# A two-layer hybrid encoder trunk, rebuilt in 512-token blocks with a token-major residual and DMA transposes

## The chip, the cores and the metric

The program runs on the eight cores of one Trainium2 chip, one sequence of the batch on each; the cores share nothing but the memory. The time is device microseconds of the slowest core.

## The reference: what is computed

Per core x is 2048 tokens by 1024 channels. Layer 0 and layer 1 have the same frame and different mixers:

```python
h   = rmsnorm(x, w0);  mix = concat(mixer_a(h), mixer_b(h)) @ w_out
x   = x + rmsnorm(mix, w1)
h   = rmsnorm(x, w2)
x   = x + rmsnorm(square(relu(h @ w_up)) @ w_down, w3)      # w_up 1024x4096, w_down 4096x1024
```

- Layer 0 projects h to 3096 columns. Half A is gated linear attention (GLA): 4 heads, a decayed state per chunk of 64 tokens, a norm per head and a silu gate. Half B is forgetting attention (FoX): 8 heads of 64, causal softmax with the bias cum[q] - cum[k] of a cumulative log gate.
- Layer 1 projects h to 2560 columns. Half C is chunked attention: 8 heads of 64, the own chunk and 8 chunks before it, with a relative-position bias. Half D is a recurrent branch: a causal convolution of width 4, two block-diagonal gates, a linear recurrence over the tokens (RG-LRU), times a gelu gate.

## The kernel before, in words

Everything on the chip is channel-major: `xT` (float32), `hT` and `mixT` (bf16) each hold all 2048 tokens, 8 tiles of 128 channels. x is loaded, transposed on TensorE in float32 (L378) and, at the end, transposed back (L1228) and stored.

The program goes stage by stage over all tokens: pre-norm and GLA with its projections, FoX head pair by head pair, output projection, MLP of layer 0, pre-norm of layer 1, chunked attention, RG-LRU, output projection, MLP of layer 1. Tokens come in four groups (n) of 512.

- A norm squares 8 tiles on ScalarE (L410, L430), adds them over channels by a matmul with ones (L399, L436), takes the logarithm and the exponential, and multiplies on VectorE (L424; L452 and L455 for the residual).
- FoX: per head pair the projections of a group are emitted ahead of the attention of the group before it. Per head a key tile gives scores (L938, with a mask matmul L943 on the diagonal), one exponential (L945) and one product (L954); three score banks rotate, and each head of a pair has an output bank of its own. A head ends with logarithm, exponential (L967, L968) and a multiply (L969). The cumulative gate goes into row 64 of the query operand by a DMA per head and group (L908).
- Chunked attention (from L1055) takes 128 queries at a time: up to five key tiles, each with a matmul that adds the bias (L1074), two exponentials, five products (L1092).
- The MLP works on 512 tokens: 256 matmuls up (L557), relu on ScalarE and square on VectorE (L561, L563), 256 down (L579).
- Weights are float32 in memory; GpSimd's queue converts each 1024x512 tile once to bf16 in a scratch (L330), the first ones at the start, the rest after the early loads have landed. SyncE loads tiles of 1 MB from the scratch into three buffers (L345).

The class Sched records each operation with what it reads and writes, in one list per engine in the order of the calls; an engine runs its list in order and waits on semaphores. SyncE's list holds all loads and stores, so one that waits holds up those behind it.

## Time and profile before

| | before |
|---|---|
| three runs, median (lowest to highest) | 2369.78 us (2366.83 to 2473.82) |
| profiled execution, slowest core's span | 2372.7 us |
| the other cores of that execution | 2357.2 to 2371.7 us |
| TensorE busy | 1888.4 us (80%) |
| ScalarE busy | 1061.8 us (45%) |
| VectorE busy | 730.3 us (31%) |
| granted TensorE clock, mean | 0.885 |
| memory traffic by DMA | 231.62 MB |

The profiled execution is 2.9 us above the median of the runs. A busy share is an average over stages with different limits; a matmul's own duration contains its pipeline, so rates are taken from runs of many matmuls. The granted clock is a share of 2.4 GHz, and its two levels are 0.5 and 1. "L557" is line 557 of the kernel.

### The profile page before, as it was taken

The numbers are of one execution on the slowest core, as the hardware profiler recorded it, in microseconds if no ns is written. First come the engines' busy times: TensorE is split into PE (matmuls) and PEld (weight loads), VectorE is DVE, ScalarE is ACT, GpSimd is POOL, SyncE is SP. The second block draws the span as 40 slices with busy tenths as digits, with TensorE's granted clock in tenths as the row PEclk, the third lists the DMA queues.
The fourth block names the chain that finished last, engine by engine and source line by source line (L and its number), as shares of the span: only waits on it lengthen the run. The fifth ranks groups of instructions, "written<-read, shape, count | busy, mean of one in ns | idle before, by whom it ended". The sixth has DMA issues, their size and how long they took to land.

```text
span 2372.7 us, 30546 instructions; the slowest of 8 cores (2357.2 to 2372.7 us)
## 1 busy us (share of the span) xinstructions
PE 1888.4 (80%) x10256; PEld 902.1 (38%) x10256; DVE 730.3 (31%) x1010; ACT 1061.8 (45%) x1944; POOL 74.1 (3%) x88
## 2 busy tenths in 40 slices
PE   5286658677889699999998387875559899999995
PEld 4033323223333244444443166662223344444443
DVE  1134651101113430505041711115655412323223
ACT  3064537475776332323132266667876323232312
POOL 0000000000000000000000300000000000000000
PEclk6597778778889799999999599998769999999998
DMA  9799999994012244344333000010012333333344
GB/s 182 66 109 140 107 119 105 105 105 53 1 54 89 72 153 142 125 142 142 142 142 142 1 1 2 2 54 1 1 48 111 126 124 144 133 150 125 142 154 148
DMA packets 85225, 231.62 MB, mean 98 GB/s; under 512 B 10561, under 2 KB 61010, under 8 KB 65362
## 3 DMA queue, kind: packets, MB, share of 16 engines
q1 hardware_dynamic: 31506, 179.54, 22.5%
q0 software_dynamic: 53568, 50.13, 20.3%
q8 instruction: 87, 1.43, 0.2%
q14 instruction: 64, 0.52, 0.1%
HBM read 271.35 MB, written 57.72 MB: 139 GB/s over the span
## 4 chain that ended last, share of the span: by engine, by line
PE 68%; ACT 11%; DMA 7%; DVE 6%; issue 5%; SPq 1%; another core or an unknown queue 1%; POOL 1%; ACTq 0%; DVEq 0%; POOLq 0%
PE bank L579 19%; PE bank L557 19%; PE bank L475 5%; DMA arena<-mixT 4%; PE bank L954 4%; PE bank L938 2%; PE bank L1092 2%; PE bank L899 2%; DMA arena<-x 2%; PE bank L399 1%; PE bank L1043 1%; ACT sqt L410 1%; PE bank L1030 1%; PE bank L735 1%; PE bank L1069 1%
## 5 line engine op out<-in xcount | busy, mean ns | idle before, releaser
L557 PE MATMUL bank<-hT,wbuf 128*128 128x512 bf16 x2048 | 447.3, 381 | 27.8 <-DMA wbuf<-wsb 21.9
L579 PE MATMUL bank<-mixT,wbuf 128*128 128x512 bf16 x2048 | 453.0, 383 | 0.0
L563 DVE TENSOR_TENSOR mixT<-ftmp 128x512 bf16<-128x512 f32 x256 | 177.0, 692 | 598.6 <-PE bank L557 544.5
L557 PEld LDWEIGHTS bank<-hT,wbuf 128*128 128x128 bf16 x2048 | 201.2, 98 | 271.5 <-issue 33.8
L579 PEld LDWEIGHTS bank<-mixT,wbuf 128*128 128x128 bf16 x2048 | 202.2, 99 | 245.0 <-issue 9.5
L561 ACT ACTIVATE ftmp<-bank 128x512 f32<-128x512 f32 x256 | 153.0, 598 | 316.1 <-PE bank L557 246.4
L430 ACT ACTIVATE sqt<-bank 128x512 bf16<-128x512 f32 x128 | 76.4, 597 | 450.1 <-PE bank L579 359.4
L945 ACT ACTIVATE arena<-bank,ncum_p 128x512 bf16<-128x512 f32 (+1 forms) x320 | 178.3, 630 | 57.5 <-PE bank L943 38.4
L954 PE MATMUL bank<-arena 128*128 128x512 bf16 (+1 forms) x320 | 133.5, 425 | 46.9 <-ACT arena L945 21.4
L938 PE MATMUL bank<-arena 65*128 65x512 bf16 (+1 forms) x320 | 125.0, 421 | 42.9 <-DMA arena<-mixT 42.9
L475 PE MATMUL bank<-mixT,wbuf 128*128 128x512 bf16 x512 | 126.8, 395 | 3.2 <-ACT arena L432 3.2
L452 DVE TENSOR_TENSOR arena<-arena 128x2048 f32<-128x2048 f32 x32 | 74.0, 2312 | 155.3 <-ACT arena L445 155.3
L424 DVE SCALAR_TENSOR_TENSOR hT<-xT,nw_sb,rstd 128x512 bf16<-128x512 f32 x128 | 93.8, 805 | 73.6 <-ACT rstd L417 71.6
L969 DVE TENSOR_TENSOR mixT<-bank,ftmp 64x512 bf16<-64x512 f32 x32 | 22.0, 689 | 297.9 <-ACT ftmp L968 216.1
L399 PE MATMUL bank<-sqt,cb 128*128 128x512 bf16 x128 | 59.7, 491 | 55.0 <-ACT sqt L410 36.4
L410 ACT ACTIVATE sqt<-xT 128x512 bf16<-128x512 f32 x112 | 66.0, 622 | 70.8 <-PE bank L399 67.3
L432 ACT ACTIVATE arena<-bank,nw_sb 128x512 f32<-128x512 f32 x128 | 87.6, 684 | 2.9 <-DVE dummyt L308 2.9
L954 PEld LDWEIGHTS bank<-arena 128*128 128x128 bf16 x320 | 34.6, 108 | 137.3 <-issue 134.9
L1102 DVE TENSOR_TENSOR mixT<-bank,ftmp 64x512 bf16<-64x512 f32 x32 | 22.0, 689 | 189.3 <-PE bank L1030 110.7
L1092 PE MATMUL bank<-arena 128*128 128x128 bf16 x560 | 53.5, 223 | 31.9 <-ACT arena L1081 31.1
L1069 PE MATMUL bank<-arena 128*128 128x128 bf16 x560 | 78.5, 223 | 0.0
L1074 PE MATMUL bank<-arena,cb 128*128 128x128 bf16 x560 | 78.4, 223 | 0.0
(167 smaller groups left out, 2069.2 us busy)
## 6 DMA issues: line engine op xcount, KB each, us to landing
wbuf<-wsb SPq DMA_DIRECT2D x154, 1024.0 KB, 5.9
wsb<-w_up POOLq DMA_DIRECT2D x16, 1024.0 KB, 45.0
wsb<-w_dn POOLq DMA_DIRECT2D x16, 1024.0 KB, 38.9
wsb<-w_in POOLq DMA_DIRECT2D x10, 1024.0 KB, 38.7
arena<-x SPq DMA_DIRECT2D x16, 512.0 KB, 13.0
out<-arena SPq DMA_DIRECT2D x16, 512.0 KB, 7.2
wsb<-w_out POOLq DMA_DIRECT2D x4, 1024.0 KB, 36.6
wsb<-w_in POOLq DMA_DIRECT2D x2, 512.0 KB, 35.0
```

Of the source, the lines that this page charges most:

```text
L410: S.act(lambda e, src=src, sq=sq: e.activation(out=sqt[sq][:], in_=src, func=AF.Square), r=[src_res_fn(c)], w=[R_sq[sq]])
L424: S.dve(lambda e, c=c: e.scalar_tensor_tensor(out=hT[:, c, blk], in0=xT[:, c, blk], scalar=nwcol(l, j, c), in1=rstd[slot][:], op0=ALU.mult ...
L475: S.pe(lambda e, bk=bk, slot=slot, c=c, m4=m4: e.matmul(banks[bk][:, :], lhsT=wbuf[slot][:, c, m4 * 128:(m4 + 1) * 128], rhs=mixT[:, c, bl ...
L557: S.pe(lambda e, bk=bk, slot=slot, c=c, f4=f4: e.matmul(banks[bk][:, :], lhsT=wbuf[slot][:, c, f4 * 128:(f4 + 1) * 128], rhs=hT[:, c, blk] ...
L561: S.act(lambda e, bk=bk: e.activation(out=rl[bk], in_=banks[bk][:, :], func=AF.Relu), r=[R_bank[bk]], w=[R_rl[bk]])
L563: S.dve(lambda e, bk=bk, f=f: e.tensor_tensor(out=uT[:, f, :], in0=rl[bk], in1=rl[bk], op=ALU.mult), r=[R_rl[bk]], w=[R_u[f]])
L579: S.pe(lambda e, bk=bk, slot=slot, f8=f8, f=f, m4=m4, fg=fg: e.matmul(banks[bk][:, :], lhsT=wbuf[slot][:, f8, m4 * 128:(m4 + 1) * 128], rh ...
L938: S.pe(lambda e: e.matmul(banks[sbk][:, c0:512], lhsT=ka[0:65, hl, kt * 128:(kt + 1) * 128], rhs=qa[0:65, hl, qs + c0:qs + 512], start=Tru ...
L945: S.act(lambda e: e.activation(out=PT[sb_i][:, c0:512], in_=banks[sbk][:, c0:512], func=AF.Exp, scale=0.125, bias=ncum[:, kt, hd:hd + 1]), ...
L954: S.pe(lambda e: e.matmul(banks[obk][:, c0:512], lhsT=va[:, kt, hl, :], rhs=PT[sb_i][:, c0:512], start=(kt == 0), stop=(kt == nkt - 1)), r ...
L1069: S.pe(lambda e, bk=bk, col=col, kt=kt: e.matmul(banks[bk][:, col:col + 128], lhsT=kT2[:, kt * 128:(kt + 1) * 128], rhs=qT2[:, hl, qsl], s ...
L1092: S.pe(lambda e, kt=kt, idx=idx, ii=ii, last=(idx == 4): e.matmul(banks[obk][:, jq4 * 128:(jq4 + 1) * 128], lhsT=va[:, kt, hl, :], rhs=PT5 ...
```

## The change

Most of the program is rewritten; sizes, precisions and the mathematics of the mixers stay. What it does:

- The residual is token-major and lives in memory (x, `x1s`, `x2s`), one tile of 128 tokens by 1024 channels at a time in three buffers `xr`. A norm is a square with a row sum on ScalarE, two operations on a column, one multiply on VectorE, and a DMA transpose from SyncE into the channel-major bf16 operand (`hTA` for the mixer, `hTM` for the MLP).
- The output projection and the down projection of the MLP are turned round (tokens on the partitions of the result), so that their norms need no matmul and no transpose.
- Work goes by block: `A0(n)` or `A1(n)` is the whole mixer of 512 tokens including its output projection, `M(l, n)` the MLP of the same tokens. The loop at the end emits A of a block and then M of it, and so on over the four blocks of layer 0 and of layer 1.
- Four PSUM banks belong to A and four to M. `Banks.get` gives the bank that was taken longest ago. Chunked attention takes 512 queries against one key tile at a time; the constant part of its bias is the bias of the exponential.
- Small chains (`chains`) are emitted a step at a time between the steps of A and M: pre-norm of the next block during attention, the residual and norm after an output projection or an MLP.
- Weights come in halves of 512 KB into six slots, in an order recorded by a first pass; the conversion of all tiles is issued at the start in that order. `S.pool` now means GpSimd.

```diff
+class Banks:
+    def get(self, hold=False):
+        for b in self.order:
+            if b not in self.held:
+                break
...
+        self.order.remove(b)
+        self.order.append(b)
+        if hold:
+            self.held.add(b)
+        return b
...
+            def norm_tail(i, t, wi, hT, R_hT):
+                S.act(lambda e: e.activation(out=hx[h][:, :], in_=xr[i][:, :], func=AF.Square, accum_out=st2[:, 0:1]), ...
+                rstd_ops(st2, R_st)
+                S.dve(lambda e: e.scalar_tensor_tensor(out=hx[h][:, :], in0=xr[i][:, :], scalar=st2[:, 0:1], in1=wbc[wi][:, :], ...
+                S.dma(lambda e: e.dma_start_transpose(out=hT[:, :, t * 128:(t + 1) * 128], in_=hx[h][:, :]),
+                      r=[res("hx", h)], w=[R_hT[t]])
...
+            def prenorm_a(l, n):
+                for t in range(4):
+                    src, Rs = xsrc(l, 4 * n + t)
+                    i = xload(src, Rs)
+                    yield from norm_tail(i, t, 0, hTA, R_hTA)
...
+            def post_a(l, n, t, pb, i):
+                y = pA[:, pb * 512:pb * 512 + 1024]
+                S.act(lambda e: e.activation(out=junk, in_=y, func=AF.Square, accum_out=st2[:, 0:1]), ...
+                rstd_ops(st2, R_st)
+                S.dve(lambda e: e.scalar_tensor_tensor(out=y, in0=y, scalar=st2[:, 0:1], in1=wbc[1][:, :], ...
+                S.dve(lambda e: e.tensor_tensor(out=xr[i][:, :], in0=xr[i][:, :], in1=y, op=ALU.add), r=Rb, w=[res("xr", i)])
+                A.free(pb)
+                A.free(pb + 1)
+                S.dma(lambda e: e.dma_start(out=x1_d[l, tt * 128:(tt + 1) * 128, :], in_=xr[i][:, :]), ...
+                yield from norm_tail(i, t, 2, hTM, R_hTM)
...
+            def out_proj(l, n):
+                for t in range(4):
+                    pb = A.pair()
+                    i = xload(src, Rs)
+                    ...    # 16 matmuls of tile t, both halves of the columns
+                    chains.append(post_a(l, n, t, pb, i))
+                    while A.held and t < 3 and len(A.held) > 2:
+                        tick()
...
+            def A0(n):
+                S.dve(lambda e: e.memset(qgz[:, :, :], 0.0), w=[R_qgz])
+                S.dve(lambda e: e.memset(Kf[n][64:65, :, :], 1.0), w=[R_K[n]])
+                b = A.get()
+                for c in range(8):
+                    S.pe(lambda e: e.matmul(bA(b)[0:48, :], lhsT=af[:, c, :], rhs=hTA[:, c, :], ...
+                S.dve(lambda e: e.tensor_copy(out=a_aug[0:16, :], in_=bA(b)[32:48, :]), r=[RA[b]], w=[R_aaug])
+                chains.append(f_chain(n, b))
...
+                for i in range(len(steps) + 2):      # steps: (head, key tile), all heads in one list
+                    if i < len(steps):
+                        c += qk(i)                   # score bank: A.get(); exponential into PT[i % 3]
+                    if i >= 2:
+                        c += pv(i - 2)               # first tile of a head: A.get(hold=True); last: finish_head, A.free
+                    yield c
+                yield from out_proj(0, n)
...
+            def post_m1(l, n, t, st2, R_st):
+                i = xload(x1_d[l, tt * 128:(tt + 1) * 128, :], R_x1[l][tt])
+                ...    # square, norm factor; then three operations on VectorE into xr[i]
+                dst = x2_d if l == 0 else out_d
+                S.dma(lambda e: e.dma_start(out=dst[tt * 128:(tt + 1) * 128, :], in_=xr[i][:, :]), ...
...
+            while ai < 8 or mi < 8:
+                if mi < 8 and mi < ai and (ai >= 8 or True):
+                    ...    # next step of M(*seqM[mi]); before its first step all four hTM transposes are emitted
+                else:
+                    ...    # next step of A0 or A1; before its first step all four hTA transposes are emitted
+                tick()
```

## Rows read from the trace of the kernel before

**Rows 1.** The page: span, and busy time and share of each engine.

```profile
span 2372.7 us, 30546 instructions; the slowest of 8 cores (2357.2 to 2372.7 us)
...
PE 1888.4 (80%) x10256; PEld 902.1 (38%) x10256; DVE 730.3 (31%) x1010; ACT 1061.8 (45%) x1944; POOL 74.1 (3%) x88
```

**Rows 2.** Windows by stage: length, busy time of each engine, clock, DMA share, GB/s.

```profile
0.00:102.00 102.00, 33.52 (x136) 24.51 (x136) 14.08 (x23) 17.92 (x29) 5.30 (x10) 0.59 0.86 127
...
327.00:718.00 391.00, 296.64 (x1542) 127.77 (x1542) 52.00 (x72) 249.54 (x451) 18.38 (x22) 0.80 0.63 72
...
806.00:1303.00 497.00, 469.05 (x2107) 207.49 (x2107) 134.59 (x166) 137.19 (x233) 10.65 (x18) 0.97 0.42 143
1303.00:1358.00 55.00, 19.75 (x45) 4.91 (x45) 46.69 (x56) 13.72 (x25) 19.90 (x15) 0.56 0.00 0
1358.00:1603.00 245.00, 196.58 (x2427) 152.11 (x2427) 30.81 (x46) 161.31 (x371) 0.00 (x0) 0.96 0.04 14
1603.00:1768.00 165.00, 92.60 (x310) 35.54 (x310) 105.05 (x164) 127.61 (x168) 0.00 (x0) 0.78 0.04 13
...
2333.00:2372.70 39.70, 16.52 (x122) 14.14 (x120) 20.11 (x21) 10.12 (x18) 0.00 (x0) 0.81 0.60 212
```

**Rows 3.** The chain of waits: start, length, what; one up projection of 512 tokens.

```profile
936.81 55.29 PE bank L557 x256
```

**Rows 4.** Timeline of forgetting attention: start, length, engine, line, count, idle before.

```profile
677.34 6.55 ACT L945 ACTIVATE arena<-bank,ncum_p 128x512 bf16<-128x512 f32 x12
...
684.41 0.59 ACT L967 ACTIVATE ftmp<-bank 64x512 f32<-64x512 f32 x1 [0.51 <-PE bank L954]
685.10 0.63 ACT L968 ACTIVATE ftmp<-ftmp 64x512 f32<-64x512 f32 x1
...
686.10 0.68 DVE L969 TENSOR_TENSOR mixT<-bank,ftmp 64x512 bf16<-64x512 f32 x1 [10.05 <-ACT ftmp L968]
...
689.48 0.69 ACT L945 ACTIVATE arena<-bank,ncum_p 128x512 bf16<-128x512 f32 x1
...
690.33 0.69 ACT L945 ACTIVATE arena<-bank,ncum_p 128x512 bf16<-128x512 f32 x1 [0.17 <-PE bank L938]
```

**Rows 5.** Windows in forgetting attention and at the MLP's start; columns as in rows 2.

```profile
594.00:612.00 18.00, 14.15 (x56) 4.87 (x56) 1.38 (x2) 15.81 (x29) 0.00 (x0) 0.84 0.00 0
658.00:671.00 13.00, 10.32 (x38) 4.04 (x39) 0.68 (x1) 10.48 (x19) 0.00 (x0) 0.61 0.00 0
...
813.00:818.00 5.00, 4.36 (x11) 1.67 (x12) 0.00 (x0) 0.60 (x1) 0.51 (x1) 0.50 0.98 316
818.00:823.00 5.00, 5.00 (x25) 2.25 (x24) 2.08 (x3) 1.20 (x2) 0.85 (x2) 1.00 0.14 39
```

**Rows 6.** SyncE's own waits: total us, times, longest us.

```profile
SPq L155 <- DMA arena<-mixT: 100.6, 16, 14.2
```

**Rows 7.** DMA issues by line: count, KB each, median us from issue to landing.

```profile
wbuf<-wsb SPq DMA_DIRECT2D x154, 1024.0 KB, 5.9
...
arena<-x SPq DMA_DIRECT2D x16, 512.0 KB, 13.0
...
arena<-mixT SPq DMA_DIRECT2D x32, 1.0 KB, 7.5
...
arena<-cw SPq DMA_DIRECT2D x1, 8.0 KB, 2.4
```

**Rows 8.** Groups of instructions by line: busy us, mean ns, idle before and releasers.

```profile
L452 DVE TENSOR_TENSOR arena<-arena 128x2048 f32<-128x2048 f32 x32 | 74.0, 2312 | 155.3 <-ACT arena L445 155.3
L430 ACT ACTIVATE sqt<-bank 128x512 bf16<-128x512 f32 x128 | 76.4, 597 | 450.1 <-PE bank L579 359.4 <-PE bank L475 50.3 <-PE bank L436 40.3
...
L1169 DVE SCALAR_TENSOR_TENSOR arena<-arena 128x512 f32<-128x512 f32 x48 | 36.1, 751 | 5.0
...
L889 DVE MEMSET arena<- 1x4096 bf16 x1 | 3.5, 3472 | 0.9 <-PE bank L914 0.9
```

**Rows 9.** Timeline of GpSimd's queue: one conversion, with the wait before its issue.

```profile
316.72 0.83 POOL L330 DMA_DIRECT2D wsb<-w_in  x1 [9.10 <-DMA wsb<-w_dn]
```

More of the change, by code:

```diff
@@ L41, in __init__, with overlay @@
         self.rs = []
+        self.al = []
+def overlay(first, second):
+    for a in first:
+        a.al.extend(second)
+    for b in second:
+        b.al.extend(first)
 class Op:
-    __slots__ = ("eng", "fn", "deps", "signal", "tick", "dma", "dsem", "dval", "prev_dval")
+    __slots__ = ("eng", "fn", "deps", "signal", "tick", "dma", "dsem", "dval", "prev_dval", "pos")
     def __init__(self, eng, fn, dma):
@@ L196, in emit, with __init__, view, claim @@
                 block.sync(lambda e: run("sp", e))
-ARENA_BYTES = 42 * 1024
-def build_program(stop_after=99):
+AR_BYTES = 73728
+NSLOT = 6
+NXR = 3
+LAG = 0.12
+class Region:
+    def __init__(self, tensor):
+        self.t = tensor
+        self.res = []
+    def view(self, off, shape_free, dt, parts=128):
+        n = 1
+        for s in shape_free:
+            n *= s
+        nbytes = n * (4 if dt == F32 else 2)
+        assert off % 32 == 0 and off + nbytes <= AR_BYTES, (off, nbytes)
+        v = self.t[0:parts, off // 2:(off + nbytes) // 2]
+        if dt == F32:
+            v = v.bitcast(F32)
+        if len(shape_free) == 2:
+            v = v.rearrange("p (a b) -> p a b", a=shape_free[0])
+        elif len(shape_free) == 3:
+            v = v.rearrange("p (a b c) -> p a b c", a=shape_free[0], b=shape_free[1])
+        return v
+    def claim(self, off, nbytes, group):
+        r = Res()
+        for (o, nb, g, x) in self.res:
+            if g != group and o < off + nbytes and off < o + nb:
+                overlay([r], [x])
+        self.res.append((off, nbytes, group, r))
+        return r
@@ new lines, with __init__, pair, free @@
+class Banks:
+    def __init__(self):
+        self.order = [0, 1, 2, 3]
+        self.held = set()
+    def get(self, hold=False):
[3 more added lines that the diff above has]
+        else:
+            raise AssertionError("no bank")
+        self.order.remove(b)
[3 more added lines that the diff above has]
+        return b
+    def pair(self):
+        free = [p for p in ((0, 1), (2, 3)) if p[0] not in self.held and p[1] not in self.held]
+        p = min(free, key=lambda q: max(self.order.index(q[0]), self.order.index(q[1])))
+        for b in p:
+            self.order.remove(b)
+            self.order.append(b)
+        return p[0]
+    def free(self, b):
+        self.held.discard(b)
@@ new lines, with __init__, pump, get @@
+class Weights:
+    def __init__(self, order, issue):
+        self.plan = order
+        self.issue = issue
+        self.log = []
+        self.slots = [None] * NSLOT
+        self.nxt = 0
+        self.lru = list(range(NSLOT))
+    def pump(self):
+        if self.plan is None:
+            return
+        while self.nxt < len(self.plan):
+            free = [i for i in self.lru if self.slots[i] is None]
+            if not free:
+                return
+            i = free[0]
+            self.lru.remove(i)
+            self.lru.append(i)
+            key = self.plan[self.nxt]
+            self.nxt += 1
+            self.slots[i] = [key, False]
+            self.issue(i, key)
+    def get(self, key):
+        self.log.append(key)
+        if self.plan is None:
+            return 0
+        for i in range(NSLOT):
+            s = self.slots[i]
+            if s is not None and s[0] == key and not s[1]:
+                s[1] = True
+                return i
+        raise AssertionError(("weight not loaded", key, self.slots))
+    def release(self, i):
+        if self.plan is None:
+            return
+        self.slots[i] = None
+        self.pump()
@@ L248, in build_program @@
[L248 to L256 removed]
+        xr = [sb("xr%d" % i, [128, D], F32) for i in range(NXR)]
@@ new lines, in late_wbc @@
+            def late_wbc(wait, loads):
+                for _ in range(wait):
+                    yield
+                for i, row in loads:
+                    load_wbc(i, row)
+            chains.append(prenorm_a(0, 0))
+            tick()
+            init0()
+            W.pump()
+            drain()
+            init1()
+            seqA = [(0, n) for n in range(4)] + [(1, n) for n in range(4)]
+            seqM = list(seqA)
+            ga = gm = None
+            ai = mi = 0
+            da = dm = 0.0
@@ L1243, in build_program @@
+            drain()
+            return W.log, tot
+        plan, totals = None, None
+        for p in range(3):
+            S = Sched(nc)
+            plan2, totals = emit_all(S, plan if p == 2 else None, totals)
+            plan = plan2
         S.emit()
```

1762 lines of the change are left out of this document (807 added, 955 removed).

## The prediction

> **What bounds the kernel now.** I read the page's busy shares first, then the span cut into stages, then the chain of waits, then short stretches of the timeline. TensorE is busy 1888.4 of 2372.7 us [rows 1], but the stages differ [rows 2]. The MLP of layer 0 runs at clock 0.97 with TensorE busy 469 of 497 us, so it is TensorE-bound, and the second has the same loops. Forgetting attention with its projections (327 to 718 us) has clock 0.80 and ScalarE busy 250 of 391 us. The RG-LRU stage (1603 to 1768) and the two ends of the program (102 and 39.7 us) are chains, and so is the pre-norm ahead of layer 1 (55 us at clock 0.56). In the MLP 256 matmuls take 55.29 us, 0.216 us each [rows 3]; I call that a unit (512 columns at the full clock).
>
> Inside attention ScalarE sets the pace at the full clock: 12 exponentials, 9 of them wide, take 6.55 us, so 0.58 us for a wide key tile and about 1.6 us for the four diagonal ones; at the lower clock (1.2 GHz) TensorE is late and the exponentials stand 0.85 us apart [rows 4]. The clock falls in such stretches (0.84 and 0.61 in two of them), and after the wait ahead of the MLP TensorE ran 5 us at 0.50, with 11 matmuls (25 in the 5 us after), so some 2.3 us are lost at each restart [rows 5]. The row copies of the cumulative gate cost SyncE 100.6 us of waits, one after the other [rows 6].
>
> **The sum, stage by stage.** Block n of a layer is now A (mixer) and then M (MLP), on TensorE in that order; nothing of one stands beside the other except small chains.
>
> MLP: 512 units a block, 110.6 us, with no norm statistics between; 8 x 111 = 888. The two MLPs of before took 497 us in layer 0 alone [rows 2]; this is a gain of some 85 us in all.
>
> Projections of layer 0: 200 units are 43 us, the small GLA matmuls some 6 (estimate from their column counts). In blocks 1 to 3 a wait comes first. The last residual of M needs a fourth x buffer where there are three, so its x1 load waits for a store to land: load, three VectorE operations, store, load, operations, some 13 us after M's last matmul with 3 to 4 us for each 512 KB (a quiet 1024 KB load took 5.9 [rows 7]). VectorE then has the block's two memsets, 1.8 and 3.5 us (the one-partition one of before took 3.47 [rows 8]), the gate copy and a scan. TensorE reaches the GLA gate 3.5 us after M and stands until about 20. So 52 us for block 0 and 67 for the others: 253.
>
> Forgetting attention: per head 2.3n + 1.6 us of exponentials at the full clock, 3.4n + 2.6 at the half. The end of a head is new: the bank allocator gives the next score the bank that was just freed, so TensorE stands until logarithm, exponential and multiply are through. By the rows of before that is 0.69 + 0.63, 0.37 to VectorE, 0.68, and a score matmul: 3.0 us, where 1.85 lay between the heads of before [rows 4]. Full clock all along gives 258 us over 32 head-blocks, half clock 352. TensorE's full-clock work is 28% of the time for n = 0 and 56% for n = 3, less than in the stretches of [rows 5]; I take half the speed for n = 0, and 8.7, 11.2 and 13.2 us a head for the others: 312. The pre-norm of the next block adds ScalarE work here, 4 x 1.45 us a block (a 512-wide square took 0.597 us [rows 8], 1024 about 1.05, and two small operations): 23. Together 335, bounds 281 and 375. The 100 us of row copies go: eight independent copies, issued under the query projection.
>
> Projections of layer 1: 160 units are 35 us, but the convolution is on VectorE (three operations of 0.751 us and three smaller a chunk [rows 8]) and starts at those 13 us; four chunks of about 5 us put the last gate at 32, and 11 projection groups (19 us) follow: 53 us, block 0 with its bias load and memsets 64: 223. The 165 us RG-LRU stage [rows 2] disappears into this.
>
> Chunk attention: eight exponentials a head and block, of 128 to 512 queries against one key tile; 2.8 us of exponentials at the pace above, 3.0 for the head's end, 0.3 for the small memsets that stand between exponential and product. 6.1 us a head at the full clock, 8.4 at the half; I take 7.8, for block 0 6.0: 234, with pre-norm 251. Bounds 201 and 268. Before, 245 us held the projections too [rows 2].
>
> Output projection and handover: 64 units in four tiles; tile 2 waits for the bank pair of tile 0, so 15.4 us. M needs all four transposed tiles. Behind the last matmul come square, two small operations, two VectorE operations of 1024 columns (1.25 us by the 2312 ns of 2048 [rows 8]), square, two small ones, one more, some 8.4 us, and the DMA transpose. No transpose by DMA is in the trace. The nearest small landing took 2.4 us, a 512 KB x load under load 13.0 [rows 7]; I take 4, nearest to the quiet rows, since the queue is mostly quiet there: 12.4 us, times 8 with the projection 222.
>
> The Trainium skill says (Advanced Engine Details and Errata, X-Bar Transpose (TRN2)) that on TRN2 transposing DMAs run as fast as regular ones; no row here shows it, and a sum by it would be some 10 us lower.
>
> Restarts at the low clock: 8 handovers, 7 starts of A behind M, 8 output projections behind attention, 23 x 2.3 = 53. Conversion of the weights: one tile each 9.9 us [rows 9], 47 tiles, with nothing in front of them now, so the DMA engines are full to about 700 us. M of block 0 waits little (24 tiles are through near 350 us, about when it ends), but loads, copies and transposes of the first two blocks land as in the 7.5 and 13.0 us rows [rows 7]: 50, between 20 and 100. Start: SyncE stands at the third converted tile before the transposes, then three x loads one after the other; 105 us (102 before [rows 2]), between 80 and 125. Tail 18 us for 39.7. The 55 us pre-norm stage goes to nothing.
>
> 888 + 253 + 335 + 223 + 251 + 222 + 53 + 50 + 105 + 18 = **2398 us**, against this execution's span of 2372.7; its median of the runs is 2369.8, so nothing is added. A measurement of this kernel tells 2% from no change. Forecast: **2400 us**, no change within that, own range 2330 to 2470.
>
> **Rivals.** *Faster: the clock holds.* If the 43 us of dense projections ahead of each attention and the 111 us of M keep TensorE at the full clock, attention falls to its lower bounds (-104), restarts mostly vanish (-40), and the wait behind M is half (-25): 2230. For it: 0.96 in chunk attention before [rows 2]. Against: that stage was dense with narrow matmuls, 0.61 and 0.84 in the open ones [rows 5].
>
> *Slower: the transposes are the queue of the handover.* All four of a block go through one queue. Their inputs stand ready about 10, 14, 18 and 20 us behind the first tile; one after the other at 10 us each the last lands at 50 instead of 24: 8 x 25 = 200 us, 2600. It decides from about 5 us each. For it: 13.0 us landings [rows 7]; against: the queue is quiet after 700 us. The Trainium skill (the same page, DGE: Hardware vs Software) rates the hardware path, which SyncE uses, as the less efficient for transposes; no row here shows that.
>
> *Slower: the low clock spreads.* If TensorE starts each A at 1.2 GHz and the VectorE waits keep it there, attention goes to its upper bounds (+57) and a third of the 310 us of projections is paid twice (+100): 2550. For it 0.56 and 0.78 in the chains of [rows 2].
>
> **Chances.** Forecast 0.46, clock holds 0.30, transposes 0.12, low clock 0.12. The forecast's range splits about 0.02 faster, 0.26 same, 0.18 slower; the first rival is nearly all faster, the others nearly all slower but for 0.04 inside. Faster 0.31, same 0.31, slower 0.38. The range reaches into both sides, 2220 to 2580.
>
> **What would show it.** Right: eight idle stretches of TensorE of 12 to 14 us between output projection and MLP, ended by a transpose; MLP blocks of 111 us at clock near 1; three microseconds between the heads with the score matmul released by the multiply; clock 0.55 to 0.8 in attention; some 17 us of TensorE idle at the start of A in blocks 1 to 3, ended by VectorE. Wrong: handovers above 20 us, transposes landing one behind the other, an MLP of block 0 that waits for conversion over 30 us, or attention at clock above 0.9.

## The result, and the profile after

The changed kernel takes 2811.2 us (four runs, 2804.49 to 2818.95), 1.186 times the kernel before (interval 1.183 to 1.190) on the same chip. The forecast was 2400 us and no change, its range 2220 to 2580: the time lies above both. Of every kernel here only the runs that nothing disturbed are compared, so a median may stand on one to four runs.

The page of the changed kernel: the header, TensorE's and ScalarE's busy time, the DMA engines' busy share in 40 slices, and the chain of waits by engine.

```profile
span 2802.9 us, 26835 instructions; the slowest of 8 cores (2774.9 to 2802.9 us)
PE 1765.2 (63%) x7647; PEld 780.5 (28%) x7800; DVE 779.9 (28%) x1203; ACT 939.8 (34%) x1875; POOL 42.7 (2%) x55
DMA  9999999992154320444213452445325631554154
PE 50%; DMA 19%; DVE 11%; ACT 9%; issue 7%; SPq 3%; DVEq 0%; ACTq 0%; POOL 0%; POOLq 0%
```

Against [rows 1] TensorE, ScalarE and VectorE together have less to do than before (VectorE by itself has 50 us more), and the span is 430 us longer: the time is in waits. DMA alone is 19% of the chain, and the DMA engines are full for the first nine slices, to about 630 us.

The span by stage (columns as in [rows 2]): the start, mixer block 0 with its handover, mixer block 1, MLP 1, mixer block 2, and the first mixer block of layer 1.

```profile
0.00:166.00 166.00, 0.02 (x1) 0.05 (x2) 15.59 (x18) 7.80 (x19) 16.15 (x23) 1.00 1.04 133
166.00:450.00 284.00, 94.34 (x440) 43.18 (x448) 57.91 (x91) 68.72 (x140) 18.65 (x23) 0.65 1.08 147
...
557.00:805.00 248.00, 128.43 (x536) 55.16 (x544) 71.66 (x105) 94.95 (x192) 2.52 (x3) 0.71 0.49 113
805.00:918.00 113.00, 112.22 (x504) 50.62 (x515) 25.68 (x37) 24.11 (x48) 0.00 (x0) 0.98 0.44 142
918.00:1162.00 244.00, 138.55 (x566) 57.05 (x576) 70.81 (x104) 111.97 (x217) 0.00 (x0) 0.75 0.30 90
...
1646.00:1823.00 177.00, 84.66 (x347) 37.33 (x353) 76.31 (x105) 74.50 (x156) 0.00 (x0) 0.74 0.43 131
```

Read the first two numbers of a row against each other. An MLP block is what it was meant to be: TensorE busy 112 of 113 us at clock 0.98, over half of the DMA engines' time free. A mixer block is not: block 0 has TensorE busy 94 of 284 us, block 2 139 of 244, and no other engine comes near the length either. Something there stands between engines.

**A load in ScalarE's list.** The first of three fences is ScalarE's timeline in the forgetting attention of block 2 (start, length, engine, line, what, and in brackets the idle time before and what ended it). L881 is an exponential, L494 the Square of the next block's pre-norm.

```profile
1015.29 1.24 ACT L881 ACTIVATE ar<-pA,ncum 128x512 bf16<-128x512 f32 x2
1023.89 1.06 ACT L494 ACTIVATE hx<-xr 128x1024 bf16<-128x1024 f32 x1 [7.35 <-DMA xr<-x]
...
1033.25 1.06 ACT L494 ACTIVATE hx<-xr 128x1024 bf16<-128x1024 f32 x1 [4.40 <-DMA xr<-x]
...
1042.29 1.06 ACT L494 ACTIVATE hx<-xr 128x1024 bf16<-128x1024 f32 x1 [4.89 <-DMA xr<-x]
```

The same stretch in SP's list (L478 loads an x tile, L503 transposes the normed tile):

```profile
1017.75 1.63 SPq L478 DMA_DIRECT2D xr<-x  x1
1027.46 1.28 SPq L503 DMA_TRANSPOSE hTA<-hx  x1
1028.85 0.51 SPq L478 DMA_DIRECT2D xr<-x  x1
```

Each load is issued only behind the transpose of the tile before it. ScalarE reaches the Square while that load is only being issued, or before, and stands until the tile is there, 4.4 to 7.4 us, while TensorE's products (L895) wait for exponentials that stand behind the Square in the list. Over the whole kernel, two of ScalarE's waits and one of TensorE's (total us, times, longest; the first row has the start in it too; L487 is the small operation of the norm behind the Square):

```profile
ACT hx L494 <- DMA xr<-x: 237.0, 15, 76.0
ACT hx L494 <- DMA xr<-x2s: 63.2, 16, 8.8
PE pA L895 <- ACT stats L487: 85.5, 11, 18.0
```

**A head's end**, the answer to the last rows of [rows 4]: logarithm, reciprocal, multiply, and the next score matmul behind the multiply.

```profile
1061.48 0.59 ACT L772 ACTIVATE ftmp<-pA 64x512 f32<-64x512 f32 x1
1062.16 0.63 ACT L773 ACTIVATE ftmp<-ftmp 64x512 f32<-64x512 f32 x1
1062.96 0.69 DVE L774 TENSOR_TENSOR mix<-pA,ftmp 64x512 bf16<-64x512 f32 x1 [5.46 <-ACT ftmp L773]
1063.91 0.58 PE L877 MATMUL pA<-ar 65*128 65x512 bf16 x1 [3.18 <-DVE mix L774]
```

This is the 3 us seam that the prediction derived from the bank allocator. TensorE's waits show that the same allocator does it at a second place, which the prediction had not priced: the projections (L588) that run beside the GLA's output norm (L742).

```profile
PE pA L877 <- DVE mix L774: 147.7, 28, 23.3
PE pA L1096 <- DVE mix L774: 104.2, 28, 9.0
PE pA L588 <- DVE ftmp L742: 46.3, 12, 5.1
```

**The start and the first handover.** The chain of waits at the start (start, length, what):

```profile
18.73 41.54 DMA wsb<-w_in
...
69.71 18.13 DMA xr<-x
...
91.19 2.06 SPq L503
...
118.64 25.37 DMA xr<-x
...
147.46 18.38 DMA hTA<-hx
```

SP stands at converted weights until 60 us; then three tiles of 512 KB (the second, at 93 us, is left out) take 18 to 25 us each, one after the other (L503 is a transpose, whose issue held SP for 2.06 us). Here are the first three of SP's four transposes ahead of MLP 0 (while weights are converted), and then the first and the last of the four ahead of MLP 2:

```profile
373.67 7.10 SPq L503 DMA_TRANSPOSE hTM<-hx  x1
384.20 11.99 SPq L503 DMA_TRANSPOSE hTM<-hx  x1
402.35 18.95 SPq L503 DMA_TRANSPOSE hTM<-hx  x1
...
1139.78 1.23 SPq L503 DMA_TRANSPOSE hTM<-hx  x1
...
1158.78 1.23 SPq L503 DMA_TRANSPOSE hTM<-hx  x1
```

The length is that of the issue alone. In the quiet it is mostly 1.23 us, in the first handover 7 to 19. Full DMA engines alone do not make it long: as far as the landings are recorded, seven transposes were issued under the conversion when no other DMA of SP was under way, and they held SP for 1.7 to 2.9 us; the five that were issued while loads, stores or transposes of SP were still under way held it for 7.1 to 18.95. The medians from issue to landing, answers to [rows 7]; `ar<-ar` are the row copies that [rows 6] waited for:

```profile
xr<-x1s SPq DMA_DIRECT2D x32, 512.0 KB, 6.7
...
hTA<-hx SPq DMA_TRANSPOSE x32, 3.1
ar<-ar SPq DMA_DIRECT2D x32, 1.0 KB, 1.7
hTM<-hx SPq DMA_TRANSPOSE x32, 4.7
```

**Where an MLP ends and the next mixer begins**, in the chain of waits behind MLP 1, whose last matmul was at 918 us: the load of the fourth residual tile, two memsets, then the gate copy (L784) that TensorE (L659) waits for.

```profile
927.14 5.86 DMA xr<-x1s
...
935.01 1.76 DVE ar L778
...
937.69 3.47 DVE ar L779
...
941.19 0.69 DVE ar L784
...
942.02 0.59 PE pA L659 x2
```

The table sets the stages beside the sum. Stages are measured between the first and last starts of their matmul lines on the slowest core, added over the blocks; what the forecast had as 53 us for restarts and 50 for the full DMA engines lies inside the measured stages. The three columns on the right belong to experiments below.

| stage, us | forecast | changed | x tiles early | 6 conversions | four repairs, 6 conversions |
|---|---|---|---|---|---|
| start | 105 | 166 | 167 | 114 | 86 |
| projections, layer 0 | 253 | 385 | 405 | 365 | 287 |
| forgetting attention | 335 | 452 | 338 | 402 | 284 |
| projections, layer 1 | 223 | 247 | 248 | 252 | 237 |
| chunk attention | 251 | 293 | 252 | 291 | 217 |
| output projection | 123 | 164 | 169 | 165 | 172 |
| handover | 99 | 178 | 172 | 122 | 123 |
| MLP | 888 | 902 | 903 | 902 | 903 |

### The profile page after: what moved, and what is told of

Read it like the earlier page. It is cut to its first block, busy times and chain, and to the rows that moved or that the text cites. A ratio compares the mean times of both kernels' runs of the same rounds, so it can differ in the third digit from the quotient of the medians.

```text
span 2802.9 us, 26835 instructions; the slowest of 8 cores (2774.9 to 2802.9 us)
## 1 busy us (share of the span) xinstructions
PE 1765.2 (63%) x7647; PEld 780.5 (28%) x7800; DVE 779.9 (28%) x1203; ACT 939.8 (34%) x1875; POOL 42.7 (2%) x55
## 4 chain that ended last, share of the span: by engine, by line
PE 50%; DMA 19%; DVE 11%; ACT 9%; issue 7%; SPq 3%; DVEq 0%; ACTq 0%; POOL 0%; POOLq 0%
PE pM L1177 16%; PE pM L1197 15%; DMA xr<-x 6%; PE pA L588 6%; DMA xr<-x1s 4%; PE pA L595 3%; DMA xr<-x2s 3%; SPq L503 3%; PE pA L895 3%; PE pA L877 3%; DMA hTM<-hx 2%; ACT hx L494 1%; DMA wsb<-w_in 1%; DVE hx L499 1%; DVE mix L774 1%
## 5 line engine op out<-in xcount | busy, mean ns | idle before, releaser
L1177 PE MATMUL pM<-hTM,wr 128*128 128x512 bf16 x2008 | 456.3, 388 | 178.4 <-DMA hTM<-hx 174.7
L1197 PE MATMUL pM<-wr,uT 128*128 128x512 bf16 x2007 | 441.0, 379 | 2.1
L1177 PEld LDWEIGHTS pM<-hTM,wr 128*128 128x128 bf16 x2048 | 203.4, 100 | 431.3 <-issue 200.5
L1182 ACT ACTIVATE rl<-pM 128x512 f32<-128x512 f32 x256 | 152.8, 597 | 382.8 <-PE pM L1177 381.8
L588 PE MATMUL pA<-hTA,wr 128*128 128x512 bf16 x935 | 247.9, 420 | 48.1 <-DVE ftmp L742 46.3
L1183 DVE TENSOR_TENSOR uT<-rl 128x512 bf16<-128x512 f32 x256 | 176.8, 692 | 354.1 <-ACT rl L1182 353.9
L1197 PEld LDWEIGHTS pM<-wr,uT 128*128 128x128 bf16 x2048 | 200.4, 98 | 241.6
L877 PE MATMUL pA<-ar 65*128 65x512 bf16 (+1 forms) x320 | 148.8, 470 | 152.5 <-DVE mix L774 147.7
L881 ACT ACTIVATE ar<-pA,ncum 128x512 bf16<-128x512 f32 (+1 forms) x320 | 186.2, 623 | 73.3 <-PE pA L877 50.6
L494 ACT ACTIVATE hx<-xr 128x1024 bf16<-128x1024 f32 x64 | 67.6, 1056 | 420.4 <-DMA xr<-x 237.0
L895 PE MATMUL pA<-ar 128*128 128x512 bf16 (+3 forms) x306 | 142.7, 467 | 90.0 <-ACT stats L487 85.5
L1096 PE MATMUL pA<-ar 128*128 128x384 bf16 (+3 forms) x221 | 89.5, 417 | 108.3 <-DVE mix L774 104.2
L559 PE MATMUL pA<-wr,mix 128*128 128x512 bf16 x499 | 123.2, 400 | 44.3 <-DVE xr L537 33.9
L588 PEld LDWEIGHTS pA<-hTA,wr 128*128 128x128 bf16 x960 | 99.7, 106 | 176.4 <-issue 91.6
L1126 PE MATMUL pA<-ar 128*128 128x384 bf16 (+3 forms) x216 | 88.5, 421 | 46.7 <-DVE ar L1111 24.0
L595 PE MATMUL pA<-wr,hTA 128*128 128x512 bf16 x375 | 102.7, 429 | 14.4 <-DVE ftmp L742 13.5
L1146 ACT ACTIVATE rl<-pM 128x512 f32<-128x512 f32 x32 | 19.1, 597 | 199.3 <-PE pM L1197 197.1
```

Of the source, the lines that this page charges most:

```text
L559: S.pe(lambda e: e.matmul(bA(pb + h), lhsT=mix[:, c, tok], rhs=wr[sl][:, k, :], start=(c == 0), stop=(c == 7)), r=[wres[sl], res("mix", c) ...
L588: S.pe(lambda e: e.matmul(bA(b), lhsT=wt.ap(c, cols), rhs=hTA[:, c, :], start=(c == 0), stop=(c == 7)), r=[wt.r(c)] + R_hTA, w=[RA[b]])
L595: S.pe(lambda e: e.matmul(bA(b), lhsT=hTA[:, c, t * 128:(t + 1) * 128], rhs=wt.ap(c, slice(0, 512)), start=(c == 0), stop=(c == 7)), r=[wt ...
L877: S.pe(lambda e: e.matmul(bA(b)[:, c0:512], lhsT=Kf[kb][0:65, hd, kc * 128:(kc + 1) * 128], rhs=qa[0:65, hd, c0:512], start=True, stop=(no ...
L881: S.act(lambda e: e.activation(out=PT[pi][:, c0:512], in_=bA(b)[:, c0:512], func=AF.Exp, scale=0.125, bias=ncum[:, kt, hd:hd + 1]), r=[RA[ ...
L895: S.pe(lambda e: e.matmul(bA(ob)[:, c0:512], lhsT=va, rhs=PT[pi][:, c0:512], start=(kt == 0), stop=(kt == nkt - 1)), r=[R_V[kt // 4], R_PT ...
```

## The experiments

All start from the changed kernel (2811 us) unless it says otherwise. **First, one suspected cause at a time.**

**x tiles early.**

```diff
+            def pre_loads(l, n):
+                return [xload(*xsrc(l, 4 * n + t)) for t in range(3)]
...
-            def prenorm_a(l, n):
+            def prenorm_a(l, n, sl=None):
...
-                    i = xload(src, Rs)
                     yield
-                    yield from norm_tail(i, t, 0, hTA, R_hTA)
+                    yield from norm_tail(sl[t], t, 0, hTA, R_hTA)
+                    if t == 0 and len(sl) == 3:
+                        sl.append(xload(*xsrc(l, 4 * n + 3)))
...
+                sl = pre_loads(*pre)
                 wt = WT("fq")
```

> Edit: in all eight mixer blocks the first three x tiles of the next block's pre-norm are loaded one projection before the attention (ahead of fq, or of cv), the fourth as soon as the first tile's scaling has been issued; the norms themselves stay among the exponentials. Theory S (ScalarE's in-order list stops at each pre-norm Square until its x tile has landed, and the attention's exponentials stand behind it): the changed kernel's trace has 71 us of such waits in block 0's attention, 17 and 20 in blocks 1 and 2, 22 in block 3 and 41 in the second layer, 171 together; with the tiles there in time nearly all of it comes back, 2811 goes to 2640 to 2700, and ScalarE's wait for an x load in the attentions falls under 20 us. Rival T (the transposes, or SP's list with them, set the pace, and the Square only shows it): the waits move from the Square to the scaling or to the transposes, and the time stays within 25 us of 2811. Rival C (block 0 is held by the conversion's DMA traffic, whatever is loaded when): only the 100 us of the later blocks can come back, 2710 to 2750.

Measured 2668.9 us, 142 less. ScalarE's waits for an x load over this whole kernel:

```profile
ACT hx L497 <- DMA xr<-x: 127.4, 3, 77.5
```

These three are the start's, where the changed kernel has 128.8 us in three. Of its other 108 us of the first row above, and of the second row, nothing is left. On TensorE the wait for the exponentials behind the Square falls from 85.5 us to this:

```profile
PE pA L905 <- ACT stats L490: 6.5, 6, 2.8
```

The waits at the heads' ends fall with it, from 147.7 and 104.2 us to 107.9 and 88.1; the three together give 135 of the 142 us.

Forgetting attention falls from 89.6, 112.4 and 133.0 us in blocks 1 to 3 to 72.1, 92.1 and 115.9, chunk attention in blocks 4 to 6 by 11 to 15 us: 96 us from blocks 1 to 6. Block 0's attention goes from 117 to 58 us, but its projections and those of block 1 take 11 us each more. Theory S holds. Rival T falls, since the transposes are all still there. Rival C falls for the attention and not for the rest: the handover of block 0 still takes 68 us.

**The start's order.**

```diff
-            chains.append(prenorm_a(0, 0))
+            chains.append(prenorm_a(0, 0, pre_loads(0, 0)))
             tick()
             init0()
-            W.pump()
             drain()
+            W.pump()
```

> Edit: at the start three x tiles are loaded at once, and the whole first pre-norm stands ahead of the first weight loads in SP's list (in the changed kernel the x loads of tiles 1 to 3 stand behind weight loads that wait for the conversion until 61 us, and then come one after the other at 18 to 25 us each). Theory S (order in SP's list and one load at a time): the first projection starts at 80 to 110 us instead of 166, and the time falls by 50 to 80 us, to 2730 to 2760. Rival C (the conversion's transfers fill the DMA engines, and what starts earlier waits for its weights): the first projection starts earlier, but TensorE then waits for converted weights by as much, and the time stays within 25 us of 2811.

Measured 2756.8 us (ratio to the kernel before 1.163, 1.158 to 1.168). The first projection starts at 83.6 us instead of 166, yet only 54 of the 82 us stay: blocks 0 and 1 moved forward into the conversion and took 9 and 23 us more. Theory S, with a third given back as rival C has it.

**Bank order.**

```diff
     def free(self, b):
         self.held.discard(b)
+        self.order.remove(b)
+        self.order.append(b)
```

> Edit: a PSUM bank that was held (a head's output, a GLA state or output) goes to the back of the list when it is freed, so that the next score or projection takes a bank whose reader is long done. Theory B (in the changed kernel the bank just freed is the oldest in the list, so it is handed out next, and TensorE waits for the head's closing Ln, Exp and multiply: 147.7 us at FoX's scores, 104.2 at the chunk attention's, 46.3 + 13.5 in the GLA part): these waits fall by half or more and the time by 80 to 200 us, to 2610 to 2730. Rival N (with one bank held and three in rotation the chain score, exponential, product sets the pace; the wait only moves to the next score): the time stays within 40 us of 2811, and the waits for the multiply turn into waits for the exponentials.

Measured 2703.9 us, 107 less. TensorE's waits in this kernel at the scores (L883) and the chunk scores (L1102), for the multiply and for exponentials:

```profile
PE pA L883 <- DVE mix L780: 41.2, 26, 2.0
PE pA L883 <- ACT ar L887: 38.7, 21, 21.7
...
PE pA L1102 <- ACT ar L1114: 32.8, 14, 5.6
...
PE pA L1102 <- DVE mix L780: 7.3, 5, 1.5
```

Theory B: 147.7 and 104.2 us become 41.2 and 7.3, and of the projections' 46.3 us for the GLA's norm nothing is left. As rival N has it for that part, 38.7 and 32.8 us come back as waits for exponentials, and the wait for those behind the Square grows from 85.5 us to 117.3, so the 203 us less waiting at the two places are worth only 107 us of time. By stage, layer 0's projections give 51 us and the two attentions 53.

**VectorE's order.**

```diff
-                S.dve(lambda e: e.memset(qgz[:, :, :], 0.0), w=[R_qgz])
-                S.dve(lambda e: e.memset(Kf[n][64:65, :, :], 1.0), w=[R_K[n]])
...
                 chains.append(f_chain(n, b))
+                S.dve(lambda e: e.memset(qgz[:, :, :], 0.0), w=[R_qgz])
+                S.dve(lambda e: e.memset(Kf[n][64:65, :, :], 1.0), w=[R_K[n]])
...
+                for _ in range(8):
+                    yield
                 S.dve(lambda e: e.scalar_tensor_tensor(out=bM(t), in0=bM(t),
```

> Edit: the MLP's closing VectorE work (which waits for loads of the residual) is emitted eight steps later, and the two memsets of a layer-0 block behind the gate copy, so that VectorE's list begins a mixer block with the copy that TensorE needs. Theory S (order in VectorE's list sets the gap between an MLP block and the next mixer block): the waits of the gate product for that copy, 79.1 us in three blocks, fall to 25 or less, those of the chunk blocks' first convolutions (62.2) by some 20, and the time by 50 to 80 us, to 2730 to 2760. Rival L (the list's order is not the bound, the later work delays the block by as much where it now stands): within 25 us of 2811.

Measured 2753.2 us (1.161, 1.155 to 1.168), 58 less. The edit also issues the load of the fourth residual tile and one load of norm weights later. Blocks 1, 2 and 3 reach their attention 28, 14 and 13 us sooner and layer 1's blocks give 14 us together, while block 0 takes 13 us more. Theory S; no run divides the gain between the memsets and the MLP's closing work.

**Now the four together, the transposes, and the sequence itself.** The first doubling of the transposes:

```diff
                 S.dma(lambda e: e.dma_start_transpose(out=hT[...], in_=hx[h][:, :]), r=[res("hx", h)], w=[R_hT[t]])
+                S.dma(lambda e: e.dma_start_transpose(out=hT[...], in_=hx[h][:, :]), r=[res("hx", h)], w=[R_hT[t]])
```

> Edit: every one of the 64 DMA transposes is issued twice, to the same place. Rival T (the transposes are what the rebuilt kernel pays for: SP's list or the DMA engines are held by them): each costs its landing once more, 32 x 3.1 + 32 x 4.7 = 250 us, and SP's list stands longer, so 150 to 300 us more than 2811. Theory S (a transpose is on the path only as the last of the four ahead of an MLP block; the pre-norm's four are needed a whole attention later): 8 handovers x 1.2 to 6 us = 10 to 50 us more, 2820 to 2860.

Measured 3058.5 us: 247 more, what rival T expected. But the edit did two things. The second copy writes what the first one writes, so SP's list waits for the first to land, ahead of the mixer and ahead of the MLP:

```profile
SPq L170 <- DMA hTA<-hx: 175.1, 32, 19.2
...
SPq L170 <- DMA hTM<-hx: 123.9, 32, 13.2
```

A repeat without that wait puts the copy into the ReLU buffer, which is idle then:

```diff
+                S.dma(lambda e: e.dma_start_transpose(out=uT[:, 0:8, t * 128:(t + 1) * 128], in_=hx[h][:, :]),
+                      r=[res("hx", h)], w=[res("uspare", t)] + [res("u", f) for f in range(8)])
```

> Edit to the changed kernel: behind each of the 64 DMA transposes stands a second one of the same tile into the ReLU buffer, which is idle then. The earlier doubling wrote the same place twice, so that SP's list stood until the first had landed (175.1 us in 32 waits of its own); this one waits for nothing. Theory S (that wait in SP's list made the 250 us, not the transposes): 64 x 1.23 us of issue, of which 4 per handover are on the path, 8 x 5 = 40 us, and some 20 under the conversion: 2820 to 2880. Rival T (the transposes themselves hold the DMA queue): 3000 or more, as before.

Measured 2939.6 us (1.239, 1.236 to 1.243), 128 more, between the two expectations. The stages divide it: 31 us at the start and 71 in block 0, where twelve spare transposes stand under the conversion, 8.5 us each; the blocks from 2 to 6 are 7 to 10 us longer, about 1 us a transpose. SP's list in the first handover of this kernel (L507 the transposes that are used, L509 the spare ones):

```profile
463.91 13.55 SPq L507 DMA_TRANSPOSE hTM<-hx  x1
477.55 13.63 SPq L509 DMA_TRANSPOSE uT<-hx  x1
```

So both were half right: a transpose is nearly free in the quiet, as S has it, and while the DMA engines are full one that follows on another holds SP, here for 6.7 to 13.7 us, as T has it.

**Interleaved.** One condition in the loop that emits the blocks:

```diff
-                if mi < 8 and mi < ai and (ai >= 8 or True):
+                if mi < 8 and mi < ai and (ai >= 8 or pm + 1 + LAG <= pa):
```

> Edit: the loop no longer emits mixer block, MLP block, mixer block in turn; a step of an MLP block is emitted whenever the next mixer block is ahead by 0.12 of a block in its share of the work, so that the two alternate on TensorE through the whole length. Nothing else changes. Theory I (in sequence the mixer's waits on ScalarE, VectorE and the loads stand open, since TensorE's list holds nothing else there): TensorE worked 1765 us of the 2803; the mixer blocks but the first took some 1466 us for about 900 of work and the MLP blocks 870 for 850, so that side by side at nine tenths they would take some 1950, with 450 for the first mixer block and 110 for the last MLP block 2300 to 2550. Rival D (side by side they get in each other's way: ReLU and squares among the exponentials, one buffer for the normed tokens, six weight slots): 2650 or more.

Measured 2576.5 us: 235 less by the order of emission alone, a little over theory I's range. TensorE's 1763 us of work lie in 2575 instead of 2803, at a mean clock of 0.86 instead of 0.83. The mixer's largest waits are still there (135.3 us at the scores, 147.7 before).

**Four repairs in sequence.** The first four edits together.

> Edit: the four edits of the first four runs together (tiles loaded early, the start's order, freed banks to the back, VectorE's order), in sequence still. Alone they gave 142, 55, 107 and 60 us against 2811. If they stand in series, as the chain of waits says, they add: 364 us, 2430 to 2480. If one hides another (the same wait at a head is counted by the bank and by the Square) or if the denser TensorE gets less clock, 2500 to 2600.

Measured 2496.2 us (1.049, 1.045 to 1.053), 315 of the 361 us that they gave one by one, 16 us above the range for "in series". Where the rest went: block 1 takes 246 us, not the 214 that VectorE's order alone gave it, with a handover of 28.8 us instead of 14 to 16. Everything before it is faster, so that it now stands in the conversion. TensorE's waits for the row copies, 2.0 us in the changed kernel, are 16.8 us here in block 0 and 21.3 in block 1.

**Interleaved and repaired**: the interleaved order with three of the edits (tiles early, start, banks).

> Edit: the interleaved order with three of the repairs (tiles loaded early, the start's order, freed banks to the back). Theory I: the start's 55 to 70 us come back in full, the other two repair waits that the other block's work now fills, so 80 to 150 us less than the interleaved order alone, 2200 to 2400. Rival D: the mixer's waits are its own in either order, so the repairs give their 300 us again.

Measured 2245.4 us, and that is 0.945 (0.940 to 0.950) of the kernel before. The repairs give 331 us here, the 303 of the three alone and some more. My theory that the other block's work would fill half of these waits falls; rival D's sum was right. The reading that fits is that one list per engine serves both blocks, so that a wait in it holds both; no run shows that by itself.

**Now the conversion.** Two kernels with six conversions, the changed one and the one with four repairs. They leave out the other 41, whose tiles are read from those six, so they compute something else with otherwise the same instructions:

```diff
             idx = len(conv)
+            if idx >= 6:
+                conv[nm] = conv[names[idx % 6]]
+                continue
             Rc = Res("wsb")
```

> Edit to the changed kernel: only the first 6 of the 47 weight tiles are converted, and every other tile's loads read one of those six, so the weights are wrong ones from the output projection on (this computes something else; all instructions but 41 conversions are the same). Theory C (the conversion's transfers, which keep the DMA engines full to about 640 us, stretch each load that stands in a chain: the first mixer block with its handover took 284 us, the second 248): the first comes to 150 to 190, the second to 215 to 235, and the time falls by 130 to 220 us, to 2590 to 2680. Rival O (only the order of the loads costs, and the DMA engines have room): under 50 us.

> Edit: the four repairs together, in sequence (2496), with only six tiles converted as in the run beside it. If conversion and repairs are separate causes, the conversion is worth here what it is in the changed kernel less the share that the early loads and the start's order have already taken: 60 to 130 us, 2365 to 2440. If the early loads already hide all of the stretched loads: under 30 us, 2465 to 2500.

Measured 2621.8 us (1.105, 1.101 to 1.109) and 2324.7 (0.980, 0.978 to 0.982): 189 and 171 us less than with all conversions. In the changed kernel it is 52 us at the start, 55 in block 0's attention, 55 in its handover and 20 in block 1's projections. Theory C. With the repairs in, 60 to 130 us were expected, which was too low: the early loads don't hide the conversion. There the first handover gives 53 us and block 1, which with the repairs begins earlier, 78. With six conversions all eight handovers are alike; TensorE's wait there in the changed kernel, and in the one with six conversions:

```profile
PE pM L1177 <- DMA hTM<-hx: 174.7, 8, 69.9
```

```profile
PE pM L1185 <- DMA hTM<-hx: 119.0, 8, 15.6
```

**The conversion kept, but moved.** Was it the bytes, or where they stand?

```diff
-            for nm in names:
+            for nm in names[:24]:
+                convert(nm)
...
                         gm = M(*seqM[mi])
+                        while late:
+                            convert(late.pop(0), R_hTM)
```

> Edit to the changed kernel (2811): the same gate. The first 24 tiles at 9.9 us keep the DMA engines full until about 240 us, where the first block's attention begins. Theory P: that attention goes from 117 to about 62 us and the handover behind it from 70 to about 15, as in the run with six conversions; the moved traffic lies beside the first MLP block (110 us, long matmul stretches) and half of the second mixer block, which stays at 240 or grows by 10 to 30: 2700 to 2740. Rival V: the second block grows by what the first gains, 2790 to 2830.

Measured 2779.4 us, some 30 less. Block 0 gains 74 (its handover 16.3 us), and block 1 loses 54: its attention takes 133 us instead of 90, with the moved conversions beside it. Both theories are in this: place matters, but here the other place was another chain of loads.

**Better versions.** The interleaved, repaired kernel with two residual tiles loaded earlier, and that with the gate:

```diff
+                            if h == 1 and fg == 3 and hf == 0:
+                                x1s = [xload(x1_d[l, (4 * n + t) * 128:(4 * n + t + 1) * 128, :], R_x1[l][4 * n + t]) for t in range(NPRE)]
```

> Edit to the repaired interleaved kernel (2245): the residual tiles 0 and 1 of an MLP block's end are loaded half a weight tile before the end instead of at it. In its trace the next MLP block's first matmuls wait 94.7 us in 27 waits for the residual's VectorE operations, which wait for those loads. Theory V: a third to a half of that comes back, 2195 to 2225. Rival N: TensorE has the other block's work there, so the wait is covered, 2235 to 2250.

> Edit to the interleaved kernel with early residual loads (2230): the conversions of layer 1's 23 weight tiles wait until the first block's normed tokens have been transposed; layer 0's 24 are issued at the start as before. Theory P (the conversion costs by standing beside the first block's chain of loads and transposes): the first handover's wait of some 25 to 70 us shrinks, 40 to 90 us less, 2140 to 2190. Rival V (the bytes cost wherever they are moved, here as waits for weights in blocks 1 and 2, which run side by side and fetch two blocks' weights): within 25 us of 2230, or slower.

Measured 2227.3 us, the best here: 0.939 (0.935 to 0.943) of the kernel before. The wait that the first edit aimed at, before and after it:

```profile
PE pM L1191 <- DVE xr L1174: 94.7, 27, 10.1
```

```profile
PE pM L1192 <- DVE xr L1175: 66.9, 21, 12.4
```

28 us of waiting went, 18 us of time came, just between the two expectations. The gate gave nothing: 2242 and 2249 us, some 18 us slower, as rival V had it.

## Why the prediction was wrong

**Right, by its own steps.** The MLP (888 forecast; 902 with the restart in front of each, clock 0.98). The restart: 11 matmuls in the first 5 us after a handover (clock 0.50) and 22 in the next, close to the 11 and 25 of [rows 5]. Transposes in the quiet: 4 us taken, 3.07 for the last one ahead of MLP 2. The handover in the quiet: 12.4 forecast, 14.2 to 16.0 in seven blocks. The wait behind an MLP: forecast to last until about 20 us and to be ended by VectorE's copy; behind MLP 1 the copy was through at 24 us, and TensorE stood there 20 us in blocks 2 and 3, 39 in block 1. The pace of attention: with the x loads out of the way blocks 1 to 3 take 72, 92 and 116 us against a forecast of 75, 95 and 111, and chunk attention 252 in sum against 251. The clock in attention, forecast at 0.55 to 0.8, was 0.51 in block 0 and 0.62 to 0.72 in the others. The row copies are gone as a cost in the changed kernel: TensorE waits 2.0 us for them.

The Trainium skill says that on TRN2 transposing DMAs run as fast as regular ones (Advanced Engine Details and Errata, X-Bar Transpose (TRN2)). In the quiet a transpose of 256 KB landed in 3.07 us beside 4.1 us, the median, for a residual store of 512 KB: not far apart, but no run here has a plain copy of the same size on the same way, so the equal rate is not shown.

**The step that failed first**: "The pre-norm of the next block adds ScalarE work here, 4 x 1.45 us a block (...): 23". It costed the instructions and not their input. The Square's x tile is loaded four times a block, each load behind the transpose before it, and while ScalarE waits for it no exponential passes. That is 142 us, 96 of them in blocks 1 to 6 where nothing is being converted. The prediction had asked of each added wait who is queued behind it, and did not ask it of this one, since it saw a norm and not a load.

**The term that was mis-sized**: 50 us for the conversion, "between 20 and 100". It is 189, by the run that leaves out 41 of the 47. The prediction took the longer landings of [rows 7] for "the first two blocks" and did not count how many stand one behind the other: three at the start (18, 19 and 25 us), four in block 0's attention, four transposes in its handover. There the rival "the transposes are the queue of the handover" happened as described, ten and more microseconds each, one after the other: 70 us instead of 15. It happened in one block and not in eight, so the rival's 200 us were wrong as well. In block 0's attention the two causes overlap: its 117 us become 58 with the x tiles early, 62 with six conversions, and 36 with six conversions and all four repairs.

**Smaller misses.** Layer 0's projections in blocks 2 and 3 take 96 us, not 67: the freed bank that is handed out next, seen at the heads and not at the GLA's output norm, is 13.5 us a block, and the closing VectorE work of the MLP with the memsets another 13.5, as their two repairs show. The output projection takes 20.5 us a block, not 15.4: TensorE waits there 33.9 us, in 16 times, for VectorE's addition in the bank pair that comes next. Set against 405 us (2803 less 2398): conversion 140 beyond its 50, x loads 96 outside block 0, projections of layer 0 112 beside the 20 of the conversion, those of layer 1 24, output projection and quiet handovers 65, MLP 14, less the 53 for restarts that the measured stages contain: 398, which leaves 7 us open.

**The rivals.** "The clock holds" did not come: mixer blocks ran at 0.65 to 0.79. "The low clock spreads" came in part: in block 2's projections the clock was 0.79, and TensorE was busy for 58 us where the forecast has 49. It goes with the waits, as the rival says: with them repaired and the conversion out the same projections ran at 0.93 with 54 us busy, and all projections and attentions, still in sequence, need 350 us less (1025 for 1377 by the table). How much of that is clock and how much waiting, no run divides. What the prediction had as a neutral fact, that nothing stands beside an A block but small chains, is worth 235 us by itself; it was priced stage by stage, and every wait that was missed was therefore paid in full.

## What to carry to other kernels

When an instruction is moved into another engine's list, price its input with it: find the line that issues the load, see what that stands behind, and ask who is queued behind the waiter. Traffic that fills the DMA engines is to be charged per load in a chain, not per byte, and to be counted for the chains that run beside it. And a schedule that emits one block after the other has no cover for what one forgets; repairs and interleaving are separate gains here (315 us, 235 us, and 584 in the best kernel with both).

## What the runs showed of the hardware

Issuing a DMA can itself hold the issuer: in the changed kernel one transpose held SP mostly 1.23 us in the quiet, 1.7 to 2.9 us while GpSimd's conversion kept the DMA engines full and no other DMA of SP was under way, and 7.1 to 18.95 us when both came together. Why is not shown. The Trainium skill says that DMAs from different issuers run on the same 16 engines and interleave, and that the time to initiate one is usually small beside the transfer (DMA: Bandwidth & Descriptors, Issuing engines are not separate DMA queues). The first half agrees: an x load took 18 to 25 us beside GpSimd's conversions and 4.6 in the median with six conversions. The second half does not hold for the transposes of the first handover: of the first three, 7.1 of 18.7, 12.0 of 28.7 and 18.95 of 34.8 us to landing were issue.

A spare transpose, issued right behind another, costs 8.5 us under the conversion and about 1 in the quiet. And TensorE's clock went with its waits: with the same number of matmuls the mean granted clock was 0.82 to 0.83 in sequence, 0.87 to 0.88 in sequence with the waits repaired and six conversions, and 0.90 to 0.91 in the best interleaved kernel.
